# A two-layer backbone step: mixers run once for all tokens, against prompt first and sample second

## The chip, the cores and the metric

The kernel runs on one core of one Trainium2 chip. The metric is the time of one execution on the device, in microseconds (us); of several runs the median counts.

## The reference

The model takes 128 prompt tokens and 256 sample tokens of width 1024 through two layers. All is computed in float32. A layer is, for each of the two sequences,

```python
h = x * (1.0 + sc1) + sh1
p = h @ w_in
mix = concat([attention, rwkv, short_conv], axis=-1) @ w_out
x = layer_norm(ALPHA * x + g1 * mix, ln1_g, ln1_b)
h = x * (1.0 + sc2) + sh2
x = layer_norm(ALPHA * x + g2 * peer_ffn(h), ln2_g, ln2_b)
```

The prompt attends to itself; the sample attends to a window of itself and to a cached context that is an input. So within a layer neither sequence needs a result of the other: they share the weights alone. The rwkv part is a recurrence in both directions, computed in chunks of 64 tokens with an inverse of a triangular matrix for each. peer_ffn is a mixture of very small experts:

```python
q = (x @ wq).reshape(128, 8, 2, 128)
sc = einsum('thpd,hpnd->thpn', q, subkeys)       # 8 heads, 2 halves, 128 keys
e = the 16 best of the 16 x 16 best pairs, for each head
act = gelu(einsum('thkd,td->thk', u_tab[e], x))
out = einsum('thk,thkd->td', softmax(score) * act, v_tab[e])
```

A token so needs 128 rows of u and 128 rows of v, each of 1024 numbers, from tables of 16,384 rows a layer.

## The kernel before

The 384 tokens are three tiles of 128 tokens; tile 0 is the prompt, tiles 1 and 2 are the sample. The program is a row of stages, each with a program for every engine. A stage ends in `clear` (L95): SyncE clears the stage's semaphores and all engines meet at a barrier, so nothing but transfers in flight passes from one stage to the next. `begin` (L316, first layer only) normalizes the input and computes the first modulation. Then each layer runs

- `project` (L443): the common input projection, 20 blocks of 24 products (L552) for all three tiles. Ten weight pieces of 1 MB are loaded by SyncE into a ring of four slots and are split, before they are used, into a high part by ACT (`split_high` L501) and a low part by DVE (`split_low` L511). At its start SyncE also loads the tables of attention and rwkv (L605 to L608, L817 to L821).
- `attention` (L611), for tile 0, 1, 2: scores (L768, L769), softmax, transposes of the probabilities (L781), products with the values (L796). GpSimd (POOL) computes the short convolution in the meantime.
- `rwkv` (L824): projections of decays and rates, Gram matrices (L1254), then for each direction five levels of a recursive inversion (L1277, L1289, with DVE at L1096 and L1122 and ACT at L996 between the products), chunk products (L1302 to L1326) and the scan.
- `output` (L1380): the product with w_out (four pieces, L1465), the residual, the norm, the modulation.
- `scoring` (L1524): 16 blocks of 24 products with wq (eight pieces), the scores with the subkeys (L1614), and on DVE the 16 best of each half (L1584 to L1590).
- `experts` (L1621): the pairs are selected on DVE (`select`, L1765 to L1801; the first tile's selection comes before anything else, the other two are interleaved with the steps). Then 384 steps, one for each tile and slot: POOL gathers 128 rows of u and 128 rows of v (L1693, 0.5 MB each) by an indirect transfer, DVE multiplies the rows of u with the tokens and sums (L1726), ACT takes the gelu (L1835) and builds a diagonal matrix from the weight (L1826), and PE adds diagonal times rows of v into two accumulators (L1857). Nine buffers are in use; a step's buffer is free when its product is done. In layer 0 the 24 MB of the next modulation weights are streamed beside the steps.
- `finish` (L1869): residual and norm.

u arrives in an order in which its rows are not contiguous, so the kernel turns it first: a turn (L247 to L313) loads 0.5 MB on ACT's queue (L261), transposes eight blocks on PE (L288), copies them with two ACT instructions (L303) and stores 0.5 MB (L274) to `u_rows`. There are 128 turns a layer, and `u_rows` must be complete before the first gather. They are placed by hand between the work of PE and of ACT, in every stage from `begin` to `scoring`, with the counts of L36; what is left is turned at the end of scoring. In layer 1 that is a tail of some turns with nothing beside it.

```python
IN_BEGIN, IN_PROJECT, IN_SCORES, IN_VALUES, IN_GRAMS, IN_LEVEL, IN_CHUNKS, IN_SCAN, IN_OUT, IN_Q = 1, 1, 2, 1, 1, 2, 2, 1, 1, 1
```

Every engine works through its own program in order. So a place in the program, not a priority, decides what a turn or a step stands before.

## Time and profile before

| | us |
|---|---|
| three runs | 3779.28, 3790.41, 3791.21 |
| median | 3790.41 |
| the profiled execution, its own time | 3795.43 |
| its span | 3793.6 |
| begin | 0 to 134 |
| layer 0: project, mixers (attention, rwkv, output, scoring), experts, finish | from 140.8, 281.6, 836, 1942 |
| layer 1: the same | from 1976, 2114, 2706, 3764 |

The span is what the profiler saw of the execution from its first to its last instruction. The table of stretches below gives for each stretch of the span how long each engine was busy in it, with the number of instructions in brackets, then the clock that was granted to PE (1.0 is full speed), the mean busy share of the 16 DMA engines, and the rate. In a timeline a row is an instruction, or several alike that follow each other: its start, its length, its engine and line, what it writes and reads; in square brackets stands how long the engine was idle before it, and after the arrow what ended the wait. PEld is the loading of weights into PE, which overlaps its products; an engine's name with a q at its end is its sequencer or queue.

### The profile page before, as it was taken

Reading aid. Unit: us, or ns where it says so; the run is one execution under the profiler, and the core shown is the slowest. Engines: PE = TensorE matmul, PEld = TensorE weight load, DVE = VectorE, ACT = ScalarE, POOL = GpSimd, SP = SyncE. Lnnn points to the kernel's source line nnn. Section 1 sums busy time; section 2 is a strip of 40 time slices with the busy share of each in tenths; the row PEclk is TensorE's granted clock in tenths of the full one; section 3 lists DMA queues with packets and bytes.
Section 4 is the critical chain, followed back from the end, with each engine's and each line's share of the span. In section 5 each row is a group of like instructions: output and inputs, shape, how many; then the busy total and the mean of one; then the engine's idle time right before and its main releaser. Section 6 shows DMA issues by size and latency. Waiting matters only on the chain. (4 is left out here: it accounts for less than half of the span.)

```text
span 3793.6 us, 36906 instructions
## 1 busy us (share of the span) xinstructions
PE 2767.8 (73%) x12342; PEld 1703.0 (45%) x12342; DVE 1900.8 (50%) x4344; ACT 945.0 (25%) x2400; POOL 1615.3 (43%) x1578
## 2 busy tenths in 40 slices
PE   5686797774777888888758769969366777777775
PEld 3575686761222333333227658859222222222221
DVE  1114655488644444444452355556485444444445
ACT  2334443331111111111123344334211111111111
POOL 0001000006777777777720100000177777777774
PEclk7797798887899999999979779979599999999998
DMA  9756466658999999999975547656799999999996
GB/s 387 304 198 202 139 243 245 230 213 301 351 397 409 411 411 410 410 408 407 409 277 202 185 157 258 233 215 211 275 353 362 400 409 407 409 406 409 408 408 254
DMA packets 323469, 1206.61 MB, mean 318 GB/s; under 512 B 39370, under 2 KB 41930, under 8 KB 311250
## 3 DMA queue, kind: packets, MB, share of 16 engines
q0 software_dynamic: 221184, 805.40, 54.1%
q10 hardware_dynamic: 75328, 274.86, 20.5%
q1 hardware_dynamic: 26772, 123.99, 8.5%
q8 instruction: 103, 1.69, 0.2%
q14 instruction: 82, 0.67, 0.0%
HBM read 1061.47 MB, written 142.64 MB: 317 GB/s over the span
## 5 line engine op out<-in xcount | busy, mean ns | idle before, releaser
L1857 PE MATMUL acc<-exp_uv,exp_diag 128*128 128x512 f32 x3072 | 1462.8, 623 | 618.8 <-ACT exp_diag L1826 618.5
L1726 DVE CUSTOM_DVE_ANT_0 exp_uv<-exp_uv,h_tok 128x1024 f32<-128x1024 f32 x768 | 940.8, 1226 | 1001.9 <-DMA exp_uv<-u_rows,exp_eid 1000.4
L1693 POOL DMA_INDIRECT exp_uv<-u_rows,exp_eid x768 | 784.9, 1022 | 1270.2 <-DVE exp_eid L1801 1006.7
L1857 PEld LDWEIGHTS acc<-exp_uv,exp_diag 128*128 128x128 f32 x3072 | 577.3, 197 | 1492.9 <-issue 1492.9
L1693 POOL DMA_INDIRECT exp_uv<-in_v,exp_eid x768 | 791.8, 1031 | 234.4 <-issue 234.4
L1835 ACT ACTIVATE exp_gel<-exp_dot 128x2 f32<-128x2 f32 x384 | 78.6, 205 | 1732.3 <-DVE exp_dot L1726 1732.3
L303 ACT COPY rows<-rows_bank 128x512 f32<-128x512 f32 x512 | 277.8, 589 | 418.7 <-PE rows_bank L288 312.8
L288 PE MATMUL rows_bank<-ident,rows 128*128 128x128 f32 x2048 | 310.3, 301 | 98.2 <-ACT rows L303 98.2
L288 PEld LDWEIGHTS rows_bank<-ident,rows 128*128 128x128 f32 x2048 | 258.1, 156 | 143.0 <-issue 140.5
L1826 ACT ACTIVATE exp_diag<-ident,exp_w 128x128 f32<-128x128 f32 x768 | 260.9, 388 | 0.1
L552 PE MATMUL project_bank<-project_hs,project_ws 128*128 128x384 f32 x960 | 188.1, 353 | 32.4 <-DVE project_hs L540 32.4
L655 POOL TENSOR_TENSOR att_conv_z<-pT 128x768 f32<-128x768 f32 x2 | 3.6, 1799 | 472.3 <-POOLq L99 472.3
L552 PEld LDWEIGHTS project_bank<-project_hs,project_ws 128*128 128x128 f32 x960 | 176.6, 200 | 33.2 <-DVE project_hs L540 33.2
L552 PE MATMUL score_bank<-score_xs,score_ws 128*128 128x384 f32 x768 | 146.8, 347 | 6.7 <-DVE score_xs L540 6.7
L552 PEld LDWEIGHTS score_bank<-score_xs,score_ws 128*128 128x128 f32 x768 | 137.4, 195 | 7.2 <-DVE score_xs L540 7.2
L1465 PE MATMUL output_bank<-output_ws,output_hs 128*128 128x256 f32 x576 | 81.0, 303 | 39.5 <-DVE output_hs L540 39.2
L483 DVE COPY pT<-project_bank 128x384 f32<-128x384 f32 x20 | 11.2, 558 | 188.8 <-PE project_bank L552 188.8
L1465 PEld LDWEIGHTS output_bank<-output_ws,output_hs 128*128 128x128 f32 x576 | 77.4, 210 | 41.0 <-issue 40.3
L158 PE MATMUL exp_bank<-ring,cond_silu 128*2 128x256 f32 x384 | 86.8, 379 | 0.0
L1277 PE MATMUL rwkv_bank<-rwkv_Dm,rwkv_Ak 128*128 128x128 f32 x480 | 65.6, 300 | 14.1 <-DVE rwkv_Ak L1096 14.1
L1122 DVE TENSOR_TENSOR rwkv_Dm<-rwkv_Dm,rwkv_bank 128x384 f32<-128x384 f32 x64 | 35.2, 549 | 71.3 <-PE rwkv_bank L1289 71.3
L1277 PEld LDWEIGHTS rwkv_bank<-rwkv_Dm,rwkv_Ak 128*128 128x128 f32 x480 | 63.3, 215 | 15.3 <-DVE rwkv_Ak L1096 15.3
(296 smaller groups left out, 2556.0 us busy)
## 6 DMA issues: line engine op xcount, KB each, us to landing
rows<-in_u ACTq DMA_DIRECT2D x256, 512.0 KB, 5.6
u_rows<-rows ACTq DMA_DIRECT2D x256, 512.0 KB, 5.2
ring<-in_w_ada SPq DMA_DIRECT2D x48, 1024.0 KB, 8.0
ring<-in_w_in SPq DMA_DIRECT2D x20, 1024.0 KB, 8.5
ring<-in_wq SPq DMA_DIRECT2D x16, 1024.0 KB, 6.8
exp_uv<-u_rows,exp_eid POOLq DMA_INDIRECT x768, 6.6
exp_uv<-in_v,exp_eid POOLq DMA_INDIRECT x768, 6.6
ring<-in_w_out SPq DMA_DIRECT2D x8, 1024.0 KB, 12.5
```

The costliest lines, as they stand in the source:

```text
L158: ins = c.nc.tensor.matmul(out, c.silu[:, k, :], w[:, k, :], start=False, stop=(k == KD - 1))
L288: ins = c.nc.tensor.transpose(r.bank[q][:, k * P:(k + 1) * P], r.came_in[:, m % ROWS_IN, f * P:(f + 1) * P], c.ident[:, :])
L303: c.nc.scalar.copy(r.turned[:, m % ROWS_OUT, 512 * q:512 * q + 512], r.bank[q][:, :]).then_inc(c.rows_free[q], 1)
L552: ins = c.nc.tensor.matmul(s.bank[b][:, 0:TOK], w[:, a, n % 2, k, :], hs[:, v, k, :], start=(k == 0 and i == 0), stop=(k == KD - 1 and i = ...
L1122: nc.vector.tensor_tensor(dst[:, g, hh, :, :], dst[:, g, hh, :, :], bank[b][:, 0:TOK].rearrange("p (t n) -> p t n", t=TILES), ALU.add).the ...
L1277: ins = mm(bank[b][:, tile_cols(t)], Ak[:, g, hh, t, :], Dm[:, g, hh, t, :], start=True, stop=True)
L1465: ins = nc.tensor.matmul(bank[b][:, 0:NW], hs[:, v, k, t * P:(t + 1) * P], w[:, a, k, :], start=(k == 0 and i == 0), stop=(k == KD - 1 and ...
L1693: nc.gpsimd.indirect_dma_start(buffer_of(n)[:, half * D:half * D + D], None, table, bass.IndirectOffsetOnAxis(eid[:, t, k:k + 1], 0)).then ...
L1726: V.tensor_tensor_reduce(buffer_of(n)[:, 0:D], buffer_of(n)[:, 0:D], h_tok[:, t, :], 1.0, 0.0, ALU.mult, ALU.add, dot[:, j % 8, n % G:n % ...
L1826: nc.scalar.activation(diag[:, n % DIAGS, :], c.ident[:, :], ACT.Identity, scale=w[:, j % 8, n % G:n % G + 1]).then_inc(S["diag_done"], 1)
L1835: nc.scalar.activation(gel[:, j % 8, :], dot[:, j % 8, :], ACT.Gelu_apprx_tanh).then_inc(S["gelu_done"], 1)
L1857: ins = nc.tensor.matmul(acc[2 * t + h][:, :], diag[:, n % DIAGS, :], buffer_of(n)[:, D + 512 * h:D + 512 * h + 512], start=(k == 0), stop ...
```

## The change

The projection stays common, but writes the prompt's and the sample's columns into two tensors. Then `mixers` runs attention, rwkv, output and scoring for the prompt alone (one tile), with the turns of u between its work; a new stage `choose` does the turns that are left and selects the prompt's experts; `mixers` runs again for the sample (two tiles), with steps of the prompt's tile between its work: POOL gathers rows, DVE, ACT and PE do a step's share at the places of `Fetches_of` (dot, gelu, diagonal, product), PE four steps behind. Five u and five v buffers serve until step 120, nine after that. `experts` does the rest of the 384 steps, one at a time instead of two. The tables are loaded at the start of each attention stage by SyncE instead of in `project`; w_out and wq are loaded and split once for each sequence. A gathered u row's buffer is free when its dot is done, a v row's when its product is done. The prompt's keys are read from its own tensor without a copy, and rwkv, output and scoring take the number of tiles as a size; output alternates two split buffers instead of four, and its norm follows all its products. The next modulation's products come every 8 steps where they came every 4 pairs.

```diff
 PH = 8
 JG = 32
 SLOTS_OF_TOKEN = PH * TOPK
-GROUP = 2
-BUFS = 9
-IN_BEGIN, IN_PROJECT, IN_SCORES, IN_VALUES, IN_GRAMS, IN_LEVEL, IN_CHUNKS, IN_SCAN, IN_OUT, IN_Q = 1, 1, 2, 1, 1, 2, 2, 1, 1, 1
+STEPS = TILES * SLOTS_OF_TOKEN
+LAG, BEHIND = 4, 2
+ROWS_PER_BUFFER = 9
+HELD = 5
+WINDOW = 120
+DIAGS = 8
+class Turns_of:
+    begin, project, scores, values, grams, level, chunks, scan, out, q = 1, 2, 1, 1, 2, 3, 1, 2, 2, 1
+class Fetches_of:
+    begin, project, scores, values, grams, level, chunks, scan, out, q = 0, 0, 2, 2, 2, 3, 2, 2, 4, 1
 SLOTS = 4
 PIECE = 2048
 N_ADA, N_PIN, N_POUT, N_PQ = 24, 10, 4, 8
 AT_IN = 0
-AT_OUT = AT_IN + N_PIN
-AT_Q = AT_OUT + N_POUT
-AT_ADA = AT_Q + N_PQ
+AT_OUT = (AT_IN + N_PIN, AT_IN + N_PIN + N_POUT + N_PQ)
+AT_Q = (AT_OUT[0] + N_POUT, AT_OUT[1] + N_POUT)
+AT_ADA = AT_Q[1] + N_PQ
 N_GATE2 = D // (PIECE // KD)
 NW_ADA = PIECE // KD
...
+def fetch_pool(c, pool, until):
+    f = c.fetch
+    u_rows = c.u_rows[0:(f.l + 1) * NK // 2].rearrange("a p (two n) -> (a p two) n", two=2)
+    v_rows = c.dram["v"].rearrange("l a p (two n) -> (l a p two) n", two=2)
+    for step in range(f.by_pool, min(until, STEPS + BEHIND)):
+        n = step
+        if n < STEPS:
+            t, k = divmod(n, SLOTS_OF_TOKEN)
+            b = f.place[n]
+            if k == 0:
+                pool.wait_ge(f.routed, 2 * t + 1)
+            if f.before[n] is not None:
+                pool.wait_ge(f.dots, f.before[n] + 1)
+            c.nc.gpsimd.indirect_dma_start(f.u[b], None, u_rows, bass.IndirectOffsetOnAxis(f.eid[:, t, k:k + 1], 0)).then_inc(c.landed_u[b], 16)
+        n = step - BEHIND
+        if n >= 0:
+            t, k = divmod(n, SLOTS_OF_TOKEN)
+            b = f.place[n]
+            if f.before[n] is not None:
+                pool.wait_ge(f.slot_done, f.before[n] + 1)
+            c.nc.gpsimd.indirect_dma_start(f.v[b], None, v_rows, bass.IndirectOffsetOnAxis(f.eid[:, t, k:k + 1], 0)).then_inc(c.landed_v[b], 16)
+    f.by_pool = max(f.by_pool, min(until, STEPS + BEHIND))
...
+def fetch_dve(c, dve, count):
+    f = c.fetch
+    V = c.nc.vector
+    for step in range(f.by_dve, f.by_dve + count):
+        n = step
+        if n < STEPS:
+            t = n // SLOTS_OF_TOKEN
+            dve.wait_ge(c.landed_u[f.place[n]], f.count[n])
+            u = f.u[f.place[n]]
+            V.tensor_tensor_reduce(u, u, f.h_tok[:, t, :], 1.0, 0.0, ALU.mult, ALU.add, f.dot[:, n:n + 1]).then_inc(f.dots, 1)
+        n = step - 2
+        if 0 <= n < STEPS:
+            t, k = divmod(n, SLOTS_OF_TOKEN)
+            if k == 0:
+                dve.wait_ge(f.routed, 2 * t + 2)
+            dve.wait_ge(f.gelu_done, n + 1)
+            V.tensor_tensor(f.w[:, n:n + 1], f.gel[:, n:n + 1], f.share[:, t, k:k + 1], ALU.mult).then_inc(f.weighted, 1)
+    f.by_dve += count
...
+def fetch_act(c, act, count):
+    f = c.fetch
+    for step in range(f.by_act, f.by_act + count):
+        n = step - 1
+        if 0 <= n < STEPS:
+            act.wait_ge(f.dots, n + 1)
+            c.nc.scalar.activation(f.gel[:, n:n + 1], f.dot[:, n:n + 1], ACT.Gelu_apprx_tanh).then_inc(f.gelu_done, 1)
+        n = step - 3
+        if 0 <= n < STEPS:
+            act.wait_ge(f.weighted, n + 1)
+            if n >= DIAGS:
+                act.wait_ge(f.slot_done, n - DIAGS + 1)
+            c.nc.scalar.activation(f.diag[:, n % DIAGS, :], c.ident[:, :], ACT.Identity, scale=f.w[:, n:n + 1]).then_inc(f.diag_done, 1)
+    f.by_act += count
...
+def fetch_pe(c, pe, count):
+    f = c.fetch
+    for step in range(f.by_pe, f.by_pe + count):
+        n = step - LAG
+        if 0 <= n < STEPS:
+            t, k = divmod(n, SLOTS_OF_TOKEN)
+            pe.wait_ge(c.landed_v[f.place[n]], f.count[n])
+            pe.wait_ge(f.diag_done, n + 1)
+            for h in range(2):
+                ins = c.nc.tensor.matmul(f.acc[2 * t + h][:, :], f.diag[:, n % DIAGS, :], f.v[f.place[n]][:, 512 * h:512 * h + 512],
+                                         start=(k == 0), stop=(k == SLOTS_OF_TOKEN - 1))
+            ins.then_inc(f.slot_done, 1)
+    f.by_pe += count
...
+def beside_pe(c, pe, q, turns, fetches):
+    if q is PROMPT:
+        rows_pe(c, pe, turns)
+    else:
+        fetch_pe(c, pe, fetches)
...
+def beside_pool(c, pool, q, fetches):
+    if q is SAMPLE:
+        c.fetch.planned += fetches
+        fetch_pool(c, pool, c.fetch.planned + HELD + BEHIND - LAG)
...
             @block.sync
             def _(sp):
-                load_attention_tables(c, sp, l, att)
-                load_rwkv_tables(c, sp, l, rw)
-                refill(c, s, sp, l, AT_IN, N_PIN - SLOTS)
+                refill(c, s, sp, l, AT_IN, N_PIN)
             @block.scalar
             def _(act):
                 for m in range(N_PIN):
                     b, r = at("proj", 2 * m)
                     act.wait_ge(full[b], r + 1)
-                    nc.scalar.copy(pT[:, 2 * m, :], bank[b][:, 0:TOK]).then_inc(free[b], 1)
+                    for q in (PROMPT, SAMPLE):
+                        ins = nc.scalar.copy(pT[q.which][:, 2 * m, :], bank[b][:, q.cols])
+                    ins.then_inc(free[b], 1)
+                    rows_act(c, act, Turns_of.project)
                     if m + 2 < N_PIN:
                         split_high(c, s, act, AT_IN, m + 2, ws, at("proj", 2 * m + 1))
-                    rows_act(c, act, 2 * IN_PROJECT)
+                    rows_act(c, act, Turns_of.project)
             @block.vector
             def _(dve):
                 for m in range(N_PIN):
                     b, r = at("proj", 2 * m + 1)
                     dve.wait_ge(full[b], r + 1)
-                    nc.vector.tensor_copy(pT[:, 2 * m + 1, :], bank[b][:, 0:TOK]).then_inc(free[b], 1)
+                    for q in (PROMPT, SAMPLE):
+                        ins = nc.vector.tensor_copy(pT[q.which][:, 2 * m + 1, :], bank[b][:, q.cols])
+                    ins.then_inc(free[b], 1)
                     if m + 2 < N_PIN:
                         split_low(c, s, dve, AT_IN, m + 2, ws)
                 pe.wait_ge(S["h_low"], TILES)
                 for n in range(N_IN):
                     weight_blocks_times_h(c, s, pe, n, at("proj", n), ws, hs)
-                    rows_pe(c, pe, IN_PROJECT)
+                    rows_pe(c, pe, Turns_of.project)
...
+def choose(c, l, spares, pick):
+    nc = c.nc
+    f = c.fetch
+    with ExitStack() as ctx:
+        s = Stage(c, ctx, f"choose{l}", [], ["vdone"], banks=1)
+        with nc.Block() as block:
+            @block.sync
+            def _(sp):
+                sp.dma_start(f.iota16[:, :], c.dram["iota16"]).then_inc(f.iota_in, 16)
+            @block.scalar
+            def _(act):
+                rows_act(c, act, NK)
+                rows_end(c, act)
+                exps_of_shares(c, act, 0)
+            @block.vector
+            def _(dve):
+                link = in_order(dve, s.named["vdone"])
+                dve.wait_ge(f.iota_in, 16)
+                select(c, link, 0, lambda: None, spares, pick)
+                rest_of_shares(c, dve, link, 0)
+            @block.tensor
...
+def mixers(c, l, q, pT):
+    nc = c.nc
+    mixT = c.fetch.h_tok[:, q.tiles[0]:q.tiles[-1] + 1, :].rearrange("p t n -> p (t n)").rearrange("p (k n) -> p k n", k=KD)
+    with ExitStack() as until_rwkv:
+        rw = rwkv_tables(c, l, q, until_rwkv)
+        with ExitStack() as until_attention:
+            att = attention_tables(c, l, q, until_attention)
+            attention(c, l, q, pT, mixT, att, rw)
+        rwkv(c, l, q, pT, mixT, rw)
+    output(c, l, q, pT, mixT)
+    scoring(c, l, q, pT)
...
+            with ExitStack() as layer:
+                sb = lambda name, shape: layer.enter_context(nc.sbuf_tensor(f"{name}{l}", shape, F32))
+                whole, more = sb("rows", [P, ROWS_IN + ROWS_OUT, D]), sb("more", [P, HELD - 1, D])
+                fetch_state(c, l, layer, whole, more)
                 with ExitStack() as mid:
-                    acc = [mid.enter_context(nc.psum_tensor(f"acc{l}_{i}", [P, 512], F32)) for i in range(6)]
-                    late = norm_inputs(c.rows.whole.rearrange("p s n -> p (s n)"))
-                    experts(c, l, h_tok, top, idx, acc, late)
-                    finish(c, l, acc, late)
+                    with ExitStack() as banks:
+                        rows_buffers(c, l, whole, banks)
+                        if l == 0:
+                            begin(c)
+                        pT = [None, mid.enter_context(nc.sbuf_tensor(f"pT{l}s", [P, N_IN, SAMPLE.tok], F32))]
+                        with ExitStack() as until_chosen:
+                            pT[0] = until_chosen.enter_context(nc.sbuf_tensor(f"pT{l}p", [P, N_IN, PROMPT.tok], F32))
+                            project(c, l, pT)
+                            mixers(c, l, PROMPT, pT[0])
+                            spares, pick = (until_chosen.enter_context(nc.sbuf_tensor(f"{name}{l}", shape, F32))
+                                            for name, shape in (("spares", [P, SPARES]), ("pick_first", [P, SLOTS_OF_TOKEN, TOPK])))
+                            choose(c, l, spares, pick)
+                    for i in range(2):
+                        c.fetch.acc[i] = layer.enter_context(nc.psum_tensor(f"acc{l}_{i}", [P, 512], F32))
+                    fetch_places(c, 0, WINDOW, HELD)
+                    fetch_places(c, WINDOW, STEPS, ROWS_PER_BUFFER)
+                    mixers(c, l, SAMPLE, pT[1])
+                with ExitStack() as end:
+                    for i in range(2, 2 * TILES):
+                        c.fetch.acc[i] = end.enter_context(nc.psum_tensor(f"acc{l}_{i}", [P, 512], F32))
+                    extra = end.enter_context(nc.sbuf_tensor(f"extra{l}", [P, 2 * (ROWS_PER_BUFFER - HELD), D], F32))
+                    c.fetch.u += [extra[:, 2 * i, :] for i in range(ROWS_PER_BUFFER - HELD)]
+                    c.fetch.v += [extra[:, 2 * i + 1, :] for i in range(ROWS_PER_BUFFER - HELD)]
+                    late = norm_inputs(end.enter_context(nc.sbuf_tensor(f"late{l}", [P, NORM_IN], F32)))
+                    experts(c, l, late)
+                    finish(c, l, late)
```

In `attention`, `rwkv`, `output` and `scoring` the calls of `rows_pe` and `rows_act` are replaced, at the same kind of place, by `beside_pe`, `beside_act`, `beside_dve` and `beside_pool` with the counts of `Turns_of` and `Fetches_of`: after a tile's scores, after each of the four pairs of heads, after each Gram block, each inversion level, each of the chunk products' parts, each scan step, each block of output and each block of q. In `attention` SyncE's program now begins with `load_attention_tables` and `load_rwkv_tables`, and in rwkv the Gram matrices have their own buffers in the prompt's pass and ring slots in the sample's.

## Rows read from the trace of the kernel before

**Rows 1.** The page, part 1: busy us, share of the span, instructions.
```profile
PE 2767.8 (73%) x12342; PEld 1703.0 (45%) x12342; DVE 1900.8 (50%) x4344; ACT 945.0 (25%) x2400; POOL 1615.3 (43%) x1578
```

**Rows 2.** Table by stretches: start:end, length, busy of each engine, PEclk, DMA share, GB/s.
```profile
281.60:378.00 96.40, 66.95 (x408) 54.97 (x406) 38.10 (x95) 43.73 (x115) 16.00 (x17) 0.77 0.62 202
378.00:651.00 273.00, 220.33 (x1734) 194.31 (x1734) 157.12 (x318) 107.89 (x225) 3.14 (x2) 0.88 0.58 203
651.00:722.00 71.00, 50.38 (x376) 49.14 (x376) 39.48 (x58) 23.57 (x38) 0.00 (x0) 0.81 0.64 252
722.00:836.00 114.00, 98.99 (x632) 98.07 (x632) 80.92 (x395) 51.49 (x81) 0.00 (x0) 0.92 0.62 217
...
880.00:1942.00 1062.00, 835.18 (x2000) 327.79 (x2000) 534.62 (x1120) 166.07 (x605) 786.59 (x758) 0.96 1.00 396
...
2114.00:2667.50 553.50, 442.01 (x3185) 401.27 (x3184) 315.88 (x865) 230.83 (x467) 19.26 (x19) 0.87 0.60 212
2667.50:2706.00 38.50, 24.18 (x110) 19.56 (x108) 0.00 (x0) 15.04 (x28) 0.00 (x0) 0.59 0.94 381
2736.00:2950.00 214.00, 139.40 (x272) 54.48 (x272) 144.77 (x359) 32.86 (x109) 168.98 (x147) 0.89 0.96 353
...
281.60:836.00 554.40, 436.65 (x3150) 396.50 (x3148) 315.62 (x866) 226.68 (x459) 19.14 (x19) 0.86 0.60 212
...
434.40:486.20 51.80, 49.85 (x417) 48.77 (x418) 26.68 (x55) 19.00 (x39) 0.00 (x0) 0.95 0.51 174
```

**Rows 3.** Timeline, steady experts of layer 1: start, us, engine, line, operation [idle before].
```profile
3739.64 1.23 DVE L1726 CUSTOM_DVE_ANT_0 exp_uv<-exp_uv,h_tok 128x1024 f32<-128x1024 f32 x1 [1.33 <-DMA exp_uv<-u_rows,exp_eid]
...
3741.55 3.67 PE L1857 MATMUL acc<-exp_uv,exp_diag 128*128 128x512 f32 x8 [1.45 <-ACT exp_diag L1826]
...
3742.20 1.23 DVE L1726 CUSTOM_DVE_ANT_0 exp_uv<-exp_uv,h_tok 128x1024 f32<-128x1024 f32 x1 [1.25 <-DMA exp_uv<-u_rows,exp_eid]
```

**Rows 4.** Line 1693 from 830 to 880 us: ns min/median/max, first and last start.
```profile
L1693 POOL DMA_INDIRECT exp_uv<-u_rows,exp_eid x6: 937/941/1166, 866.0 to 879.9; - x6
L1693 POOL DMA_INDIRECT exp_uv<-in_v,exp_eid x5: 941/1165/1504, 867.4 to 878.5; - x5
```

**Rows 5.** Timeline, PE's first products of attention, layer 0.
```profile
284.23 1.10 PE L749 MATMUL att_bank<-pT,att_rotate 128*128 128x256 f32 x4 [2.33 <-PEq L99]
```

**Rows 6.** Timeline, ACT in layer 1's turns after scoring.
```profile
2670.98 0.59 ACT L303 COPY rows<-rows_bank 128x512 f32<-128x512 f32 x1 [1.44 <-DMA u_rows<-rows]
...
2673.49 0.59 ACT L303 COPY rows<-rows_bank 128x512 f32<-128x512 f32 x1 [1.44 <-DMA u_rows<-rows]
```

**Rows 7.** Timeline, PE in layer 0's projection.
```profile
169.34 1.03 PE L288 MATMUL rows_bank<-ident,rows 128*128 128x128 f32 x8
...
177.16 1.94 PE L288 MATMUL rows_bank<-ident,rows 128*128 128x128 f32 x8 [2.62 <-ACT rows L303]
...
183.74 1.04 PE L288 MATMUL rows_bank<-ident,rows 128*128 128x128 f32 x8
```

**Rows 8.** Timeline, SP's first and last table transfer in the projection.
```profile
140.80 0.33 SPq L605 DMA_DIRECT2D att_cosT<-in_cosT  x1
...
147.64 0.43 SPq L821 DMA_DIRECT2D rwkv_level_mask<-in_level_mask  x1
```

**Rows 9.** Groups by line, layer 0's mixers: busy us, mean ns, idle before.
```profile
L1465 PE MATMUL output_bank<-output_ws,output_hs 128*128 128x256 f32 x288 | 40.5, 302 | 19.6 <-DVE output_hs L540 19.3 <-DVE pT L1445 0.3
...
L515 DVE TENSOR_TENSOR output_ws<-ring,output_ws 128x2048 fp32r<-128x2048 f32 x4 | 9.0, 2286 | 4.1 <-ACT output_ws L508 4.1
...
L508 ACT CAST output_ws<-ring 128x2048 fp32r<-128x2048 f32 x4 | 7.4, 1896 | 11.1 <-PEq L99 11.1
```

**Rows 10.** Timeline, PE in layer 0's scoring: one q block and one turn.
```profile
738.56 4.41 PE L552 MATMUL score_bank<-score_xs,score_ws 128*128 128x384 f32 x24
...
742.81 1.04 PE L288 MATMUL rows_bank<-ident,rows 128*128 128x128 f32 x8
```

**Rows 11.** The page, part 6: KB each, median us to landing.
```profile
exp_uv<-u_rows,exp_eid POOLq DMA_INDIRECT x768, 6.6
```

993 lines of the change are left out of this document (494 added, 499 removed).

## The prediction

> **What bounds the kernel now.** I read the views in the order of the row groups. The page's busy line first [rows 1]: TensorE (PE) is busy 73% of the span, more than any other engine. That share is a mean over stages of two kinds, so the next view is the table by stage [rows 2], where two columns matter: PE busy against the length of the stretch, and the DMA share. From 880 to 1942 us (experts of layer 0) the DMA share is 1.00 at 396 GB/s: there the gathers set the pace. From 281.6 to 836 us (the mixers: attention, rwkv, output, scoring) PE is busy 436.65 of 554.40 us and the DMA share is 0.60: PE and the waits between engines set the pace, and DMA has room. The change puts gathers into that room. To do so it must have the prompt's experts chosen before the sample's mixers start, so it runs the mixers twice.
>
> The steady steps of the experts [rows 3] show what one moved step is worth: DVE begins a dot product every 2.56 us (3739.64, 3742.20), and its wait before is for the gathered row; PE needs 3.67 us for the products of two steps, so 1.84 us a step, and DVE 1.23 us. **A step moved saves 2.56 us where DMA is the bound and costs 1.84 us of PE where PE is the bound.** Only what falls into idle PE time is free. That is the core of this forecast.
>
> The reference time: the profiled execution took 3795.4 us with a span of 3793.6, 5.0 us above the median of the runs shown, so I sum differences and subtract 5.0 at the end. About 0.3% (11 us) is what a measurement of this kernel can tell from no change.
>
> **Experts.** The plan moves 20 + 62 + 16 + 16 = 114 of the 384 steps into the sample's attention, rwkv, output and scoring (its counts: 2 per score group and 2 per head pair, rwkv's five places, 4 per output block, 1 per q block). At 2.56 us that is 292 us a layer. The selection of the first tile leaves the stage too: the stage begins at 836 us and the first gather issues at 866.0 [rows 4], 30 us. So -322 us a layer. What I keep as it is: the slower beginning (353 GB/s over 2736 to 2950 us [rows 2], while DVE is busy 144.77 of 214 with selections and dots) and the weights of the next adaLN.
>
> **Choose.** The same selection returns as a stage of its own, with nothing but the last turns of u beside it: 28 us of DVE, 2.3 us of barrier (PE's wait before its first product of attention [rows 5]), exps and shares: 32 us. In layer 0, 18 + 40 + 75 = 133 places hold all 128 turns before this stage; in layer 1 there is no first stage to turn in, 40 + 75 = 115 are done by then, and 13 remain at 2.5 us each (the copies at 2670.98 and 2673.49, each waiting for a store to land [rows 6]): 33 us, then the exps: 43 us. Before, layer 1 had a turn tail of 38.50 us at 0.94 DMA share [rows 2], which goes.
>
> **Project.** Two turns a block where there was one. PE begins a turn at 169.34 and the one two blocks later at 183.74, a period of 14.4 us, and once in it waits 2.62 us for ACT's copies [rows 7]. Two more turns at 1.04 us fill part of that wait, and two-part copies and two more turns on ACT (each 2 x 0.59 us [rows 6]) lengthen the period, so I take 15.7 us: +13 us over ten periods, between 0 (all in the wait) and +28 (ACT's and PE's additions in series). DMA doesn't bound it: 40 turns x 2.5 us and ten weight pieces of 1 MB (2.6 us each at 396 GB/s) are 126 us, below 157.
>
> **The mixers, stage by stage** (before 96.4 + 273 + 71 + 114 = 554.4 us [rows 2]); each pays its start twice (barrier 2.3 us [rows 5]), and attention and rwkv now load their own tables, formerly 15 transfers beside the projection (issues from 140.80 to 147.64 [rows 8], eight of them attention's): about 8 us with the barrier, an estimate from half of these issues and a landing like the gathers'.
> - Attention. (96.4 - 8)/3 = 29 us a tile. Prompt 8 + 29 = 37. Sample 8 + 59, and 20 steps x 1.84 = 37, of which I let 9 fall into PE's idle time (96.4 - 66.95 = 29 us for three tiles): 95.
> - rwkv. The ten inversion levels of a layer are the repeated piece: five took 51.80 us, 10.4 each, with PE busy 49.85 [rows 2]. Without their two turns (1.04 us each [rows 10]) they hold 7.9 us of PE for three tiles. Sample: 5.3 + 3 steps x 1.84 = 10.8. Prompt: 2.6 + 3 turns, where three turns at 2.5 us of DMA bound it near 7.2 (7.5 by the row, a little less as four loads run ahead). So 10 levels go from 104 to 72 + 108 = 180: **three turns and three steps moved per level, and still 7.6 us a level lost.** The rest, 169 us: prompt a third (56) plus 21, since chains from engine to engine have as many links for one tile as for three (rwkv leaves PE idle 52.7 us, and I keep two thirds of the rest of that beyond the prompt's third): 149 with the levels. Sample two thirds (113) plus 32 steps x 1.84 = 59, less 14 into idle PE: 266.
> - Output. Four weight pieces must be split again (a cast of 1.90 and a subtraction of 2.29 us a piece [rows 9], 17 us) and the norm no longer lies beside products. Prompt 71/3 + 19 = 43. Sample 47 + 29 (16 x 1.84) + 11 (half of the stage's 20.6 us of idle PE again, for the norm) = 87.
> - Scoring. 16 blocks at 24 products (4.41 us at three tiles), one turn (1.04) [rows 10] and the scores, 5.7 us a block, 91 of 114. A narrow block is no third of a wide one: 24 products of width 256 take 24 x 40.5/288 = 3.4 us in output [rows 9], where width 384 takes 4.41. Prompt 16 x 3.8 + 11 = 72; sample 16 x 5.5 + 20 = 108.
> Sum: prompt 301, sample 556.
>
> **Small edits.** The separate reading of keys by the prompt (without a copy) saves some tenths of a us twice: nothing. Gelu between exps makes ACT load its tables some times more; ACT, busy 43.73 of 96.40 us in attention and 107.89 of 273 in rwkv, hides them, or, without that cover, they are a few us. w_out and wq come twice, 12 MB a layer: at 0.6 DMA share hidden. The second pass's barriers are in the sums above; the one more round of a stage's end for choose: +2.
>
> **Sum.** Layer 0: project +13, mixers and choose 301 + 32 + 556 - 554 = +335, experts -322, +2: +28 us. Layer 1: +13, 301 + 43 + 556 - 592 (its 553.5 and the tail of 38.5) = +308, -323, +2: 0. Together 3795.4 + 28 = 3823, less 5.0: **3818 us**.
>
> **Bounds of the unknown.** No row shows a gather beside mixers. Below: free, when it lies wholly in idle PE time; the sample's mixers have at least two thirds of the 118 us of idle PE, 79 a layer, against the 9 + 14 = 23 I let in: -56 a layer. Above: PE and DVE one after the other, 1.84 + 1.23 us a step: +140 a layer if for all 114. I stay near the PE price, since in the levels, the nearest row, PE is busy 49.85 of 51.80.
>
> **A rule against it.** With DVE busy with selections (830 to 880 us), the gathers' issues on POOL took 0.94 to 1.50 us [rows 4]; two issues a step are then 3.0 us, below the 3.6 us that a step has in a level of 10.8. By these rows POOL doesn't bound. The Trainium skill, SBUF — State Buffer, section "SBUF: two separate sides", says that while VectorE runs an operation in its two-port mode, GpSimd is kept from the port that it shares and can't write a transfer's descriptors, so that the transfer seems blocked. By that rule gathers among rwkv's VectorE work come later than these rows say, which is the slower rival below.
>
> **Rivals.**
> 1. *Steps and turns fall into the idle time* (faster). For: the mixers leave PE idle 118 us a layer, the clock is only 0.77 in attention and 0.81 in output [rows 2], where denser work could raise it, and the slow beginning of the experts (353 against 396 GB/s) may be hidden. Against: the levels are full. If 56 us a layer more fit and 10 of the slow beginning go: 2 x 66 less, 3818 - 132 = 3686.
> 2. *Gathers late in the mixers* (slower). Place: the dot on DVE, which waits for a gather in five held buffers while the mixers' own DVE work stands behind it, and PE behind that. A landing takes 6.6 us [rows 11]. It decides once a level's three rows land more than 10.8 us apart from the last three, or issues go beyond 1.8 us. Price: DVE's 1.23 us a step added to PE's for the 62 steps of rwkv, 76 us a layer at most, half of it likely: 3818 + 76 = 3894.
> 3. *The prompt's mixers wait for turns* (slower, small): 75 x 2.5 = 190 us of DMA and 12 pieces of 2.6 are 221 below 301; only levels touch it, in the sum.
>
> **Chances.** The forecast, within about 40 us of 3818: 0.5, of which 0.08 fall below 3779, 0.1 within 11 us of 3790 and the rest above. Rival 1: 0.28. Rivals 2 and 3: 0.22. So faster 0.36, the same 0.10, slower 0.54. The range takes in rival 1 at 3686, and rival 2 up to most of its full price (3818 + 152 = 3970): 3685 to 3945; the forecast's own is 3778 to 3858.
>
> **What would show it.** Right: in the changed trace the sample's levels near 10.8 us with PE over 0.9 busy, prompt mixers near 300 us, sample mixers near 555, experts near 785 and 735. Rival 1: sample mixers under 500. Rival 2: DVE's idle time in rwkv put down to the gathered rows, and POOL's issues well over 1.0 us. Wrong altogether: experts that don't shrink by about 320 us, or a projection that grows by 30.

## The result: slower by 2.5%, and the profile after

The changed kernel took 3878.89 us in the median of four runs (3865.58 to 3899.92), the kernel before 3790.06; the ratio is 1.0246, interval 1.0195 to 1.0297. The forecast was 3818, slower: the sign held, but the step that was forecast is 28 us, and 89 were measured. The time lies 21 us above the forecast's own range (to 3858); it lies in the wide one, which runs from 3685, faster, to 3945, so that this says little. The profiled execution is the slowest of the four, 3899.92 us, 104.5 above the profiled one of before. The runs of the changed kernel lie 34 us apart, these four of before 12; but beside the later experiments the kernel before has lain 34 us apart too (3783.47 to 3817.08 in seven runs).

First the page's busy line, to be held against [rows 1].

```profile
PE 2855.5 (73%) x13182; PEld 1768.7 (45%) x13182; DVE 2010.4 (52%) x5134; ACT 1112.1 (29%) x3048; POOL 1652.5 (42%) x1598
```

PE's share is the same 73%, over a longer span: 88 us more of work, and 17 us more of standing still. A share says nothing here; the table by stretches does. It is the view of [rows 2], for layer 0 of the changed kernel: prompt's attention, rwkv, output, scoring, then choose, then the sample's four, then the experts.

```profile
294.00:329.00 35.00, 15.70 (x81) 12.28 (x81) 7.16 (x26) 12.12 (x39) 6.98 (x14) 0.66 0.77 251
329.00:489.60 160.60, 109.85 (x834) 95.98 (x834) 63.32 (x226) 75.49 (x182) 0.93 (x1) 0.88 0.81 307
489.60:535.20 45.60, 23.68 (x168) 22.02 (x169) 19.59 (x22) 18.43 (x26) 0.00 (x0) 0.80 0.87 335
535.20:620.00 84.80, 75.95 (x512) 75.18 (x512) 41.18 (x137) 35.54 (x65) 0.00 (x0) 0.74 0.49 174
620.00:650.50 30.50, 0.00 (x0) 0.00 (x0) 27.84 (x89) 1.59 (x2) 0.00 (x0) 0.50 0.05 18
650.50:756.70 106.20, 67.48 (x284) 43.57 (x284) 55.05 (x125) 28.90 (x90) 60.12 (x58) 0.74 0.68 243
756.70:1025.00 268.30, 229.37 (x1168) 153.88 (x1168) 188.75 (x460) 76.83 (x236) 128.11 (x126) 0.89 0.72 259
1025.00:1109.90 84.90, 57.36 (x273) 39.64 (x273) 49.59 (x88) 23.08 (x50) 35.09 (x32) 0.84 0.80 291
1109.90:1223.70 113.80, 90.61 (x528) 72.25 (x528) 80.63 (x314) 37.73 (x79) 35.67 (x32) 0.90 0.69 231
1223.70:2001.70 778.00, 618.53 (x1560) 228.61 (x1560) 406.50 (x992) 146.41 (x574) 558.38 (x536) 0.98 1.00 393
```

The fourth row is the odd one: PE is busy 75.95 of 84.80 us, so it hardly waits, but the clock is 0.74. In the scoring of before, with three tiles, it was 0.92 [rows 2]. Stage by stage against the forecast, from barrier to barrier in us (the mixers before took 554 in layer 0):

| stage | forecast | layer 0 | layer 1 |
|---|---|---|---|
| project, longer by | 13 | 10 | 12 |
| prompt: attention | 37 | 33 | 35 |
| prompt: rwkv | 149 | 161 | 159 |
| prompt: output | 43 | 46 | 46 |
| prompt: scoring | 72 | 85 | 93 |
| choose | 32, 43 | 31 | 38 |
| sample: attention | 95 | 106 | 106 |
| sample: rwkv | 266 | 268 | 267 |
| sample: output | 87 | 85 | 84 |
| sample: scoring | 108 | 114 | 119 |
| experts, shorter by | 322, 323 | 330 | 321 |

Over both layers four lines lie above the forecast by 95 us: the prompt's scoring (+34), the sample's attention (+22), the prompt's rwkv (+22), the sample's scoring (+17). The others take some 18 of them back, and 77 are left: the profiled execution, 3899.92, against the 3823 that the sum gave for one.

### The profile page after: what moved, and what is told of

Same layout as the page of the kernel before. It is cut to its first block and busy times, and to the rows that moved or that the text cites. A ratio compares the mean times of both kernels' runs of the same rounds, so it can differ in the third digit from the quotient of the medians.

```text
span 3898.1 us, 41250 instructions
## 1 busy us (share of the span) xinstructions
PE 2855.5 (73%) x13182; PEld 1768.7 (45%) x13182; DVE 2010.4 (52%) x5134; ACT 1112.1 (29%) x3048; POOL 1652.5 (42%) x1598
## 5 line engine op out<-in xcount | busy, mean ns | idle before, releaser
L461 PE MATMUL acc<-more,rows 128*128 128x512 f32 x1712 | 820.8, 612 | 192.1 <-ACT rows L447 179.6
L423 DVE CUSTOM_DVE_ANT_0 rows<-rows,fetch_h_tok 128x1024 f32<-128x1024 f32 x536 | 655.0, 1223 | 437.9 <-DMA rows<-u_rows,fetch_eid 435.4
L402 POOL DMA_INDIRECT rows<-u_rows,fetch_eid x536 | 560.3, 1045 | 302.0 <-issue 155.5
L409 POOL DMA_INDIRECT more<-in_v,fetch_eid x428 | 452.6, 1057 | 386.9 <-PE acc L461 288.4
L461 PEld LDWEIGHTS acc<-more,rows 128*128 128x128 f32 x1712 | 305.2, 192 | 638.7 <-issue 386.5
L461 PE MATMUL acc<-extra,rows 128*128 128x512 f32 x928 | 447.1, 609 | 145.5 <-ACT rows L447 130.8
L423 DVE CUSTOM_DVE_ANT_0 extra<-extra,fetch_h_tok 128x1024 f32<-128x1024 f32 x232 | 284.2, 1225 | 297.3 <-DMA extra<-u_rows,fetch_eid 297.0
L447 ACT ACTIVATE rows<-ident,fetch_w 128x128 f32<-128x128 f32 x768 | 296.2, 386 | 0.4 <-issue 0.2
L409 POOL DMA_INDIRECT extra<-in_v,fetch_eid x232 | 241.6, 1041 | 78.7 <-issue 65.5
L402 POOL DMA_INDIRECT extra<-u_rows,fetch_eid x232 | 239.0, 1030 | 79.0 <-issue 70.2
```

The lines of the kernel that those rows point to most:

```text
L402: c.nc.gpsimd.indirect_dma_start(f.u[b], None, u_rows, bass.IndirectOffsetOnAxis(f.eid[:, t, k:k + 1], 0)).then_inc(c.landed_u[b], 16)
L409: c.nc.gpsimd.indirect_dma_start(f.v[b], None, v_rows, bass.IndirectOffsetOnAxis(f.eid[:, t, k:k + 1], 0)).then_inc(c.landed_v[b], 16)
L423: V.tensor_tensor_reduce(u, u, f.h_tok[:, t, :], 1.0, 0.0, ALU.mult, ALU.add, f.dot[:, n:n + 1]).then_inc(f.dots, 1)
L447: c.nc.scalar.activation(f.diag[:, n % DIAGS, :], c.ident[:, :], ACT.Identity, scale=f.w[:, n:n + 1]).then_inc(f.diag_done, 1)
L461: ins = c.nc.tensor.matmul(f.acc[2 * t + h][:, :], f.diag[:, n % DIAGS, :], f.v[f.place[n]][:, 512 * h:512 * h + 512], start=(k == 0), sto ...
```

## Experiments

**Both passes bare.** Theory 1 is the forecast's: a step or a turn costs what it takes of PE, less a little. Its rivals are those of the prediction. Two kernels have nothing beside the mixers; `b_bare` is the kernel before, `a_bare` the changed one.

```diff
 b_bare
-IN_BEGIN, IN_PROJECT, IN_SCORES, IN_VALUES, IN_GRAMS, IN_LEVEL, IN_CHUNKS, IN_SCAN, IN_OUT, IN_Q = 1, 1, 2, 1, 1, 2, 2, 1, 1, 1
+IN_BEGIN, IN_PROJECT, IN_SCORES, IN_VALUES, IN_GRAMS, IN_LEVEL, IN_CHUNKS, IN_SCAN, IN_OUT, IN_Q = 1, 1, 0, 0, 0, 0, 0, 0, 0, 0
 a_bare
-WINDOW = 120
+WINDOW = 0
 class Turns_of:
-    begin, project, scores, values, grams, level, chunks, scan, out, q = 1, 2, 1, 1, 2, 3, 1, 2, 2, 1
+    begin, project, scores, values, grams, level, chunks, scan, out, q = 1, 2, 0, 0, 0, 0, 0, 0, 0, 0
 class Fetches_of:
-    begin, project, scores, values, grams, level, chunks, scan, out, q = 0, 0, 2, 2, 2, 3, 2, 2, 4, 1
+    begin, project, scores, values, grams, level, chunks, scan, out, q = 0, 0, 0, 0, 0, 0, 0, 0, 0, 0
```

> The kernel before with no turn beside its mixers: they are all turned behind scoring instead. Read from it: the length of the four mixer stages with nothing beside them. Theory 1 (a turn costs the PE time it takes, less a little that falls into idle time): 554 us become about 460 in layer 0, and the tail behind scoring is 90 turns at 2.5 us, 225 us (layer 1: 108 turns, 270 us). Rival (turns lie in PE's idle time anyway): 530 us or more.

> The changed kernel with no turn beside the prompt's mixers and no gathered step beside the sample's; the turns go to choose, the steps to the experts. Read from it: the two mixer passes with nothing beside them, and by their difference from the changed kernel (326 and 573 us in layer 0) what a turn and a step cost there. Theory 1 (a step costs about PE's 1.84 us less what falls into idle time, some 1.6): sample about 390, prompt about 240. Rival 2 (gathers come late, or DVE and PE one after the other): sample 310 or less, since each of 114 steps then costs 2.3 us or more. Rival 1 (steps lie in idle time): sample 500 or more. Prompt plus sample less the bare mixers of before is what running them twice costs by itself: theory 1 says some 165 us a layer.

Measured: 4049.78 and 4225.74 us, of which only the stages count. First the table by stretches of `b_bare` (rwkv, output, attention), then that of `a_bare` (the sample's scoring, output and rwkv, then the prompt's rwkv).

```profile
357.40:586.70 229.30, 175.33 (x1350) 154.16 (x1350) 156.07 (x318) 57.50 (x129) 3.14 (x2) 0.86 0.05 20
586.70:646.60 59.90, 41.89 (x312) 41.03 (x312) 39.49 (x58) 15.05 (x22) 0.00 (x0) 0.81 0.41 159
285.80:357.40 71.60, 45.21 (x261) 36.44 (x261) 38.08 (x94) 23.27 (x77) 16.13 (x17) 0.64 0.02 6
```

```profile
1022.60:1095.90 73.30, 59.42 (x464) 58.26 (x464) 60.57 (x266) 29.73 (x47) 0.00 (x0) 0.92 0.36 130
972.20:1022.60 50.40, 28.63 (x208) 27.63 (x209) 29.57 (x40) 12.70 (x16) 0.00 (x0) 0.74 0.41 156
800.80:972.20 171.40, 127.30 (x920) 112.86 (x920) 110.73 (x274) 43.93 (x109) 2.28 (x2) 0.81 0.07 26
321.90:424.80 102.90, 68.07 (x466) 58.11 (x466) 63.27 (x226) 29.82 (x89) 0.92 (x1) 0.78 0.01 2
```

Before, bare: 71.6 + 229.3 + 59.9 and 99 of scoring until DVE's last instruction, 460 us, as expected (460). The changed kernel, bare: prompt 24 + 103 + 35 + 100 = 262, sample 59 + 172 + 50 + 73 = 354, together 616. **Running the mixers twice costs 156 us a layer by itself** (165 was expected). This is the first half of the answer. The figures are one execution's each, but the two layers of `a_bare` agree within 5 us in every stage of the mixers.

The second half is the price of a step, the length of a sample stage less its bare length, over its steps:

| stage | steps | longer by | us a step |
|---|---|---|---|
| attention | 20 | 106 - 59 = 47 | 2.3 |
| rwkv | 62 | 268.3 - 171.4 = 96.9 | 1.56 |
| output | 16 | 84.9 - 50.4 = 34.5 | 2.2 |
| scoring | 16 | 113.8 - 73.3 = 40.5 | 2.5 |
| all | 114 | 219 | 1.9 |

In attention PE, four steps behind, has the products of 16 of these 20 steps (64 in the trace, four a step); the other engines have all 20.

The experts of `a_bare` take 1055.2 us in layer 0 against 778.0: a step taken out of them is worth 277/114 = 2.43 us. So the steps gain 58 us a layer, not the 105 that the sum's prices gave (292 less 114 x 1.84, with 23 of that in idle time). In rwkv a step costs less than PE's 1.84 us; in scoring it costs what it saves. Rival 1 falls (354 us bare, not 500 or more), and rival 2 as a general price falls too (not 310 or less).

With this, layer 0 adds up: two passes +156, steps +219, choose +31, project +10, the turns -31 (63 us beside the prompt, where they cost 94 beside three tiles), experts -330. That is +55; from the start of project to the end of the experts, 56 were measured.

**The prompt's narrow q products.** Theory 3, formed on the odd row above: it is the products of 128 columns for which the clock stays down. The finer table of the changed kernel's prompt scoring in layer 0:

```profile
540.00:560.00 20.00, 19.02 (x90) 19.02 (x90) 5.41 (x3) 5.82 (x11) 0.00 (x0) 0.50 0.67 230
560.00:580.00 20.00, 20.00 (x105) 20.00 (x105) 7.71 (x33) 6.41 (x13) 0.00 (x0) 0.55 0.66 239
580.00:600.00 20.00, 20.00 (x184) 20.00 (x183) 12.40 (x36) 13.49 (x26) 0.00 (x0) 1.00 0.54 195
```

PE is busy throughout, yet at 0.50 of its clock (the lower of its two levels, 1.2 GHz) until about 578 us; then the same work runs at 1.00, and it does 184 instructions in 20 us where it did 90 and 105.

```diff
 def weight_blocks_times_h(...):
+            moving, out = hs[:, v, k, :], s.bank[b][:, 0:hs.shape[-1]]
+            if hs.shape[-1] == P:
+                moving, out = moving.unsqueeze(1).to_broadcast([P, 2, P]), s.bank[b][:, 0:2 * P]
-            ins = c.nc.tensor.matmul(s.bank[b][:, 0:hs.shape[-1]], w[:, a, n % 2, k, :], hs[:, v, k, :],
+            ins = c.nc.tensor.matmul(out, w[:, a, n % 2, k, :], moving,
```

> The changed kernel, but the prompt's q products in scoring take each token column twice (256 columns instead of 128, the second half unused): more work for PE, same weights. In the changed kernel these 24 products take 5.36 us for the first 45 us of the stage, at a granted clock of 0.50 with PE busy 19 of 20 us, and the stage 84.8 and 92.7 us. Theory 3 (it is the narrow products for which the clock stays at its lower level): the clock comes to 1.00 within some 20 us, as in the scoring of before, a block takes about 4.5 us, the stage about 82 us in both layers, a little shorter in layer 1 in spite of the doubled work. Rival (the clock comes back after a time, whatever the width): blocks of 9 us for the first 45 us, the stage 95 us or more in both layers.

Measured: 3867.38 us, ratio to before 1.0195 (1.0163 to 1.0227); the stage took about 73 us in layer 0 and 76.3 in layer 1. So far theory 3. But of the runs below that left the products narrow, some had the clock back after 20 us too (`a_noq`: stages of 75 us, 0.96 in the second 20 us), others later (`a_tables`: 89 us in layer 1). With the turns between them, the time of the clock's return differs from execution to execution, and with it the stage, from 75 to 93 us.

It is not the only stage that differs so. The prompt's rwkv took from 158 to 172 us in the profiled executions of code that is the same there, and the experts of layer 1 took 737.9 us in the changed kernel and 721.8 in `a_wideq`, with the same steps. There the gathers ran slower for a while, at the clock's upper level; the rows are 250 us from the same place of both, first the changed kernel's, then `a_wideq`'s:

```profile
3231.70:3481.70 250.00, 179.53 (x370) 62.66 (x368) 119.71 (x279) 46.76 (x187) 194.50 (x183) 1.00 1.00 381
```

```profile
3205.10:3455.10 250.00, 191.72 (x396) 67.30 (x395) 128.03 (x298) 50.19 (x199) 190.35 (x196) 1.00 1.03 409
```

So 16 of the 43 us between these two executions have nothing to do with the q products; what slows the gathers there stays open. The width of the q products needed a case without the turns' play:

> a_bare with the prompt's q products at 256 columns. In a_bare the prompt's scoring ran at clock 0.50 from beginning to end in both layers, 100.2 us, with PE busy all the time. Theory 3 (narrow products alone keep the clock at its lower level): the clock comes to 1.00, the stage falls to about 65 us in both layers though PE gets twice the columns. Rival (it is the turns that bring the clock back, or the stages before that hold it down): clock 0.50, a block of 24 products about 6 us or more, the stage 105 us or more.

Measured: the stage took 63.5 and 63.6 us, against 100.2 and 100.2 in `a_bare`. The same 20 us of both, first `a_bare`, then `a_barewide`:

```profile
480.00:500.00 20.00, 20.00 (x96) 20.00 (x95) 7.80 (x35) 5.48 (x10) 0.00 (x0) 0.50 0.30 106
```

```profile
480.00:500.00 20.00, 20.00 (x170) 20.00 (x169) 16.19 (x55) 8.26 (x16) 0.00 (x0) 1.00 0.16 54
```

PE was busy 20.00 of 20.00 us in both. Narrow and without turns, the clock stayed at 0.50 for the whole stage; with each column taken twice it rose, and PE did twice the columns in 37 us less. The two kernels differ in the width of these products alone, and both layers of each agree: without turns, the width decides it. That the turns help a narrow stream is not refuted by this: with turns between narrow blocks the clock came back in both layers of every run that has them, sooner or later. Of the 156 us that two passes cost, 37 are this. The Trainium skill, TensorE: Matmul & The Clock Gate, section "HAM oscillation — how this bites in real kernels", ties a clock that falls back to waits between groups of thin products; these rows have no such waits, and the clock did not come up all the same.

For `a_warmq` the condition of that line reads `hs.shape[-1] == P and n < 4`.

> As a_wideq, but only the first four of the prompt's 16 q blocks take 256 columns; the other twelve are narrow again. a_wideq brought the stage to 73 and 76 us at clock 1.00. If a clock that is up stays up through narrow products: stage 70 to 77 us, narrow blocks of about 3.6 us with their turn. If narrow products let it fall again: blocks of 7.2 us, the stage about 100 us.

Measured: about 70 and 74 us, total 3859.83 in a single run. A clock that four wide blocks had brought up stayed up through the twelve narrow ones, of which seven had a turn behind them in layer 0 and the last five had none. The rows hold the narrow blocks of layer 0 with turns, then those without:

```profile
556.20:582.50 26.30, 26.30 (x241) 26.30 (x240) 17.38 (x52) 17.17 (x33) 0.00 (x0) 1.00 0.76 296
582.50:597.00 14.50, 14.50 (x132) 14.50 (x131) 9.79 (x45) 4.88 (x12) 0.00 (x0) 1.00 0.10 38
```

**The tables.** They go to choose:

```diff
 def choose(...):
                 sp.dma_start(f.iota16[:, :], c.dram["iota16"]).then_inc(f.iota_in, 16)
+                load_attention_tables(c, sp, l, tables[0])
+                load_rwkv_tables(c, sp, l, tables[1])
```

> The changed kernel with the sample's attention and rwkv tables loaded in choose, beside the selection, instead of at the start of the sample's attention. If PE's wait for the last table (656.81 is its first product, 6 us after the stage began) is on the path: 6 us a layer less, 12 in all, about 0.997 of the changed kernel. If the wait is hidden by something else at the start of the stage: no difference.

Measured: 3872.27 us, 1.0192 (1.0156 to 1.0227) to before; the intervals overlap with the changed kernel's, so the time alone doesn't tell. The stages do: the sample's attention took 98.9 and 101.3 us instead of 106, so the wait was on the path. In layer 0 that is a gain of 7 us. In layer 1, where turns still run in choose, choose took 43.0 us instead of 37.7 and gave it back.

**Who waits in the sample's scoring.** Of PE's waits in the changed kernel's (waits by releaser: total us, times, longest), the first row is the one that the steps brought:

```profile
PE acc L461 <- ACT rows L447: 10.4, 6, 1.9
PE score0s_bank L1801 <- PEq L112: 3.3, 1, 3.3
```

PE waits for diagonals. ACT's diagonal needs DVE's dot two steps ahead, and DVE's dots stand behind a split and the search for the best 16, two blocks at a time. If PE ran further behind, it would not meet that.

```diff
-LAG, BEHIND = 4, 2
+LAG, BEHIND = 6, 2
```

> The changed kernel with PE six steps behind DVE instead of four. Theory 4 (in scoring and output a step costs PE 2.54 and 2.15 us instead of 1.84 because PE stands waiting for ACT's diagonals: 10.4 us in scoring, layer 0): these waits go, scoring falls from 114 and 119 us by 8 to 10, attention or output by some us; 10 to 25 us less in all. Rival 2's form (it is the landing of rows that is late): no gain, since the gathers are issued no earlier; PE's waits move to the rows of v.

Measured: 3915.56 us, slower, 1.0303 (1.0248 to 1.0357). Both theories are in it. Scoring fell to 100.8 us in both layers (theory 4: 13 and 18 us). But rwkv rose to 289.8 and 287.0, and attention by 5 to 6 us, for the lag has a second use: POOL issues gathers up to HELD + BEHIND - LAG steps ahead, so two fewer now. DVE's waits for gathered rows in layer 0's sample rwkv, first in the changed kernel, then in `a_lag6`:

```profile
DVE rows L423 <- DMA rows<-u_rows,fetch_eid: 15.3, 10, 2.5
```

```profile
DVE rows L423 <- DMA rows<-u_rows,fetch_eid: 74.1, 32, 5.1
```

So rival 2's mechanism is real, and the changed kernel stands just clear of it: two steps less of lead cost 20 us a layer in rwkv.

**Steps taken out of single places.** `a_noq` has no steps beside the sample's scoring, `a_noscores` none behind the sample's attention scores.

```diff
 a_noq
-    begin, project, scores, values, grams, level, chunks, scan, out, q = 0, 0, 2, 2, 2, 3, 2, 2, 4, 1
+    begin, project, scores, values, grams, level, chunks, scan, out, q = 0, 0, 2, 2, 2, 3, 2, 2, 4, 0
 a_noscores
-    begin, project, scores, values, grams, level, chunks, scan, out, q = 0, 0, 2, 2, 2, 3, 2, 2, 4, 1
+    begin, project, scores, values, grams, level, chunks, scan, out, q = 0, 0, 0, 2, 2, 3, 2, 2, 4, 1
```

> The changed kernel without the 16 steps beside the sample's scoring; the experts do them. By the bare kernel these 16 steps cost 40.7 us there (113.9 against 73.2), 2.54 us each, where the experts need 2.56. So no difference in time (within 5 us): scoring 73 us, experts 41 us longer. If the experts can't take them at 2.56 us, because their beginning is bound by the selection on DVE anyway, it is slower by up to 10 us a layer; if the selection hides them, faster by up to 20 a layer.

Measured: 3861.13 us, 1.0184 (1.0129 to 1.0239). Scoring fell to 73.2 and 74.1 us, the experts rose to 819.7 and 757.9: 41 us less there and 42 more here in layer 0, as expected, so there the 16 steps gain nothing where they stand. In layer 1 it was 45 less and 20 more, against a changed kernel whose experts were slow in that layer (737.9 us, where other executions took 722 to 734), so that layer decides nothing. That the median is lower than the changed kernel's is not explained by the steps; in the profiled execution the prompt's clock came back early (75 us twice).

> The changed kernel without the 4 steps behind the sample's attention scores. There DVE waits 4.2 us for a gelu that stands behind ACT's 16 exps and table loads, with the softmax behind it, and PE 12.1 us for the probabilities. If that coupling is what attention's extra 11 us over my sum are: attention falls by 4 x 1.84 + some 8 = about 15 us, the experts take 4 steps more, 10 us: 5 us a layer less. If it is only PE's time: 3 us a layer more.

Measured: 3878.96 us, 1.0201 (1.0142 to 1.0261), no difference. Attention fell by 10 us in both layers, the experts of layer 0 rose by 9. The coupling is there: these rows are PE's wait for the sample's probabilities in the changed kernel and in `a_bare`, and in `a_noscores` the longest of these waits was 5.4 us again. But taking the steps away gives back what it takes.

```profile
PE att0s_bank L962 <- DVE att0s_prob L913: 13.6, 2, 12.1
```

```profile
PE att0s_bank L962 <- DVE att0s_prob L913: 6.5, 2, 5.4
```

None of these runs touches a second cost of the steps in attention, at its end. POOL issues the last gathers there, and the next stage begins 9.0 us after the last issue is through, on every engine, though the other engines' work is done before that issue (changed kernel, layer 0):

```profile
746.78 0.94 POOL L409 DMA_INDIRECT rows<-in_v,fetch_eid  x1 [0.31 <-issue]
756.68 0.52 POOL L1115 MEMSET rwkv0s_s_init<- 128x512 f32 x1 [8.96 <-POOLq L112]
```

In `a_bare` the stage's last work was done 1.8 us before its end, so about 7 us a layer go here. The last rows landed at 751.7 us, 3.1 us before POOL passed the barrier. In every stage of this execution that has gathers POOL passed it 0.9 to 3.1 us after the last landing, never before; so the end of the stage seems to wait for it, but no run moved the last gathers to see. In the three later stages POOL's last issue lies 9 us and more before the barrier, beside other work.

**Repairs together.** `a_best` has the four wide blocks, the tables in choose, and PE two steps further behind in the sample's scoring alone, so that the lead of the gathers is kept elsewhere.

```diff
 def scoring(...):
-                        beside_pe(c, pe, q, Turns_of.q, Fetches_of.q)
+                        if q is PROMPT or n >= 2:
+                            beside_pe(c, pe, q, Turns_of.q, Fetches_of.q)
...
+                if q is SAMPLE:
+                    fetch_pe(c, pe, 2 * Fetches_of.q)
```

> Three repairs together on the changed kernel: the first four q blocks of the prompt wide (stage 71 to 75 us instead of 77 to 94), the sample's tables loaded in choose (6 to 7 us a layer), and in the sample's scoring alone PE two steps further behind, with the lead of the gathers kept (13 to 18 us a layer by a_lag6's scoring). Sum: 10 + 6 + 15 a layer, some 60 us: about 3820, still 0.5 to 1% above the kernel before. If the repairs overlap or one takes back another: 3850 or more. It would be as fast as the kernel before only if the two passes' own cost, 162 us a layer by the bare kernels, were smaller than that.

Measured: 3819.69 us, 1.0067 (1.0043 to 1.009): 59 us below the changed kernel, as the sum of the three says, though choose of layer 1 took 6 us longer than in the changed kernel. Scoring took 99.9 and 100.3 us, rwkv 268.8 and 266.7. One more wait showed up while these were read: in the changed kernel's experts of layer 0, PE's first product has this wait before it, 13.8 us of which lie in the stage.

```profile
PE acc L461 <- DMA exp_rows_mod<-in_b_ada: 23.3, 1, 23.3
```

PE waits there for the bias of the next modulation, which SyncE issues behind seven loads. Before, the first selection stood there.

```diff
 a_best2, beyond a_best
 def experts(...):
+                if not last:
+                    sp.dma_start(rows_mod[0:1, :], dram["b_ada"][l + 1:l + 2]).then_inc(S["bias_in"], 16)
                 load_for_norm(c, l, sp, c.late_in, late, 1, "ln2")
...
-                if not last:
-                    pe.wait_ge(S["bias_in"], 16)
                 while f.by_pe < ALL:
                     if f.by_pe in ada_at:
+                        if ada_at[f.by_pe] == 0:
+                            pe.wait_ge(S["bias_in"], 16)
 def attention(...):
+                        if t == 1:
+                            beside_act(c, act, q, Turns_of.scores, Fetches_of.scores)
                         act.wait_ge(S["maxed"], t + 1)
 def output(...):
-                pe.wait_ge(S["h_low"], q.n)
...
+                        if n == 0:
+                            pe.wait_ge(S["h_low"], i + 1)
```

Beyond these lines, the prompt's attention loads sink and conv_w alone in place of the eight tables, DVE and POOL await these two, and PE none.

> a_best with four more waits taken away. First, PE waits for the next modulation's bias before its first product of it, not at the start of layer 0's experts (there PE stood 13.8 us into the stage until the bias landed, behind seven loads of the norm on SyncE's queue, and POOL 15.8 us behind PE; the bias is now loaded first): layer 0's experts 778 become 765 to 770. Second, the prompt's attention loads and awaits only the two tables it reads: 5 to 7 us a layer. Third, output's products of the first tile wait for that tile's split alone: 2 us each, four times. Fourth, ACT does the steps' gelus before the second sample tile's exps: PE's 12.1 us wait for probabilities becomes about 6. Sum 10 + 12 + 8 + 12, some 40 us: about 3780, level with the kernel before (3790) or a little below. If these waits only hand over to others: 3800 to 3820.

Measured: 3805.85 us, 1.0032 (1.0017 to 1.0046), 14 us below `a_best` where 40 were expected. The experts of layer 0 took 771.4 us (7 less), the prompt's attention 29.9 and 27.0 (4 and 6 less). The prompt's rwkv took 4 us longer in layer 0 and 4 less in layer 1. The sample's attention stayed at 98.1 (PE's wait for the probabilities fell from 12.1 to 8.0 us, and 2.3 us of that came back as a wait for ACT's copies of them), and output didn't move. Half of the four changes brought nothing. It is the fastest form found, and still a little slower than the kernel before.

## Why the prediction was right, and where its size was off

- **The sign.** Right, and for the reason given: the mixers run twice cost more than the moved steps gain. The terms that were mis-sized are named below. Some errors also cancel: the sum's terms give the sample's four stages 370 us without steps and 187 for the steps, together 556; measured were 354 and 219. That the sample's mixers are only 17 us off in layer 0 is in part luck.
- **What bounds the kernel, and what a step is worth.** Right. The bare kernels show the two passes' own cost (156 us a layer), and a moved step is worth 2.43 us in the experts (2.56 was taken). In rwkv the sample's levels run wall to wall on PE, 10.51 us each from the second level of a direction on by this timeline (a level's first products, then the next level's), where 10.8 was forecast.

```profile
825.42 1.95 PE L1474 MATMUL rwkv0s_bank<-rwkv0s_Dm,rwkv0s_Ak 128*128 128x128 f32 x16
...
835.93 1.95 PE L1474 MATMUL rwkv0s_bank<-rwkv0s_Dm,rwkv0s_Ak 128*128 128x128 f32 x16
```

- **The experts, choose, project, the sample's rwkv and output.** Right within 8 us each. The experts' term is so by luck: 277 us of steps where 292 were forecast, and 53 for the rest where the selection's 30 were, in spite of the bias wait.
- **The prompt's scoring: "Prompt 16 x 3.8 + 11 = 72".** The largest miss, +34 us over both layers. The block's 3.8 us supposed the clock that the three-tile scoring had [rows 2]. At 1.00 a block with its turn does take 3.75 us; at 0.50, for the first 43 and 50 us here, it takes 7.2. I read the clock column to find where denser work could gain, and not to ask what thinner work would lose.
- **The sample's attention and scoring: a step at PE's 1.84 us, less what falls into idle time.** +22 and +17. Measured: 2.3 and 2.5 us a step. The lacking part is idle time of PE, not its work. In scoring it is coupling: DVE, ACT and PE each have the step in their own order, so PE waits for a diagonal (10.4 us, and `a_lag6` took 13 and more away). In attention the softmax waits behind a gelu (12.1 us where it was 5.4), for which ACT also loads its tables twice between the exps, 1.28 us each; and the stage's end costs 7 us. The 9 us of idle time that the sum gave to attention's steps were not to be had: PE's idle time grew from 19 to 39 us. The prediction had this as the upper bound, 1.84 + 1.23, and took the levels as the nearest row for all places. It was near only for rwkv.

```profile
683.74 1.28 ACT L441 ACT_TABLE_LOAD   x1
685.03 0.20 ACT L441 ACTIVATE fetch_gel<-fetch_dot 128x1 f32<-128x1 f32 x1
685.26 1.28 ACT L860 ACT_TABLE_LOAD   x1
```

- **The prompt's rwkv: "three turns at 2.5 us of DMA bound it near 7.2".** +22. The levels came out between 6.6 and 9.1 us, 8.1 in the mean. ACT waits there for stores of turned rows: the row below (the prompt's rwkv of layer 0) is 39.6 us in 29 waits. By these waits the transfers do hold the levels, but I let "four loads run ahead" lower the price, and most of the waiting is for the stores, three buffers deep. No run with more buffers shows what the stores alone cost; ACT also waits 25.5 us there for the turns' products.

```profile
ACT rows L330 <- DMA u_rows<-rows: 39.6, 29, 3.0
```

- **Rivals.** The measured time lies near rival 2's (3894), but not for its reason: DVE waited only 15.3 us for gathered rows in the sample's rwkv, its place and price; that stage came out at 268 as forecast. `a_lag6` shows that the mechanism waits two steps away. What rival 1 hoped for came in rwkv only (1.56 us a step), and little of it as idle time: there PE's idle time fell by 5 us, from 44 to 39, and PE was busy 102 us longer for 62 steps, not 114, at a granted clock of 0.89 where `a_bare` had 0.81.
- **The rule on GpSimd's descriptors.** By that rule of the Trainium skill (SBUF — State Buffer, section "SBUF: two separate sides") the gathers' issues would have grown beside rwkv's VectorE work where that runs in the two-port mode; which operations here do, no run shows. The issues didn't grow: the 62 issues for u in the sample's rwkv took 937 ns in the median and 1717 at most; in the steady experts of before (3100 to 3700 us) those for u took 1009 and 1723.

```profile
L402 POOL DMA_INDIRECT rows<-u_rows,fetch_eid x62: 933/937/1717, 759.1 to 1002.7; - x62
```

What stays open: how much of the runs' spread the clock's return, the prompt's rwkv and the gathers of layer 1 explain (they were seen in profiled executions only), what sets the clock's return when turns stand between narrow products, and whether the sample's attention ends sooner with its last gathers issued elsewhere.
